# The first weight pieces asked for one row block's root later

**Profiler page.** One profiled execution on the slowest core, in us unless ns is written; L12 is line 12 of the kernel. 1 busy time (PEld: TensorE's weight loads), 2 busy tenths in 40 slices (PEclk: granted clock), 3 DMA queues, 4 the chain that ended last, 5 costly groups with the idle time before them and its releaser, 6 DMA issues.

```text
span 270.2 us, 4462 instructions; the slowest of 8 cores (264.4 to 270.2 us)
## 1 busy us (share of the span) xinstructions
PE 256.3 (95%) x1412; PEld 120.4 (45%) x1412; DVE 165.7 (61%) x273; ACT 105.0 (39%) x189; POOL 88.1 (33%) x113
## 2 busy tenths in 40 slices
PE   7879996999999999999999999999999999999990
PEld 2335543455455444444444444444444444444440
DVE  1662755367796834888757527888557316655574
ACT  2554321312744746254433443554333332222141
POOL 1589895000200298300001587000001892000011
PEclk9999998899999999999999999999999999999997
DMA  5999999999900596000001880000003400000025
GB/s 129 249 144 172 166 203 169 170 246 241 184 26 0 181 348 217 2 0 1 0 2 78 295 248 2 1 1 2 0 1 158 155 5 2 0 0 1 4 106 206
DMA packets 9337, 27.80 MB, mean 103 GB/s; under 512 B 2417, under 2 KB 3201, under 8 KB 8546
## 3 DMA queue, kind: packets, MB, share of 16 engines
q0 software_dynamic: 2720, 11.63, 23.2%
q1 hardware_dynamic: 6594, 15.88, 18.1%
HBM read 26.78 MB, written 9.24 MB: 133 GB/s over the span
## 4 chain that ended last, share of the span: by engine, by line
PE 80%; DMA 12%; DVE 2%; issue 1%; ACT 1%; POOL 1%; DVEq 0%; SPq 0%; POOLq 0%; ACTq 0%
PE pP L406 55%; PE pO L447 10%; PE pP L447 10%; DMA w_in_bf<-w_in 10%; DMA xt<-xp 3%; PE pT L382 2%; PE pW L416 1%; ACT junk L535 1%; POOL rx L880 1%; DVE xsb L694 1%; DVE xsb L684 0%; PE pP L360 0%; DVE xt L778 0%; DVE xt L770 0%; DVE sa L757 0%
## 5 line engine op out<-in xcount | busy, mean ns | idle before, releaser
L406 PE MATMUL pP<-hT,w_in_bf 128*128 128x512 bf16 x768 | 174.5, 382 | 3.1 <-DMA w_in_bf<-w_in 2.4
L406 PEld LDWEIGHTS pP<-hT,w_in_bf 128*128 128x128 bf16 x768 | 73.9, 98 | 89.1 <-issue 5.5
L535 ACT ACTIVATE junk<-xt 128x1025 bf16<-128x1025 f32 (+1 forms) x33 | 34.9, 1059 | 44.6 <-DVE xt L770 37.4
L880 POOL TENSOR_TENSOR rh<-ssh,neghalf 128x1 f32<-128x1 f32 (+1 forms) x17 | 9.3, 547 | 107.0 <-ACT junk L535 105.8
L880 POOL TENSOR_TENSOR rx<-ssx,neghalf 128x1 f32<-128x1 f32 (+1 forms) x17 | 10.2, 604 | 61.9 <-ACT junk L535 61.9
L447 PE MATMUL pP<-w_out_bf,mix 128*128 128x512 bf16 x128 | 29.3, 379 | 0.0
L447 PE MATMUL pO<-w_out_bf,mix 128*128 128x512 bf16 x128 | 29.1, 379 | 0.0
L613 ACT ACTIVATE A<-cu_ext,consts_sb 128x512 f32<-128x512 f32 x16 | 11.6, 722 | 44.3 <-DVE cu_ext L739 41.9
L786 DVE SCALAR_TENSOR_TENSOR xt<-xt,rh,fgb 128x1024 f32<-128x1024 f32 (+1 forms) x16 | 22.7, 1419 | 3.9 <-POOL rh L880 3.9
L910 POOL TENSOR_TENSOR s2buf<-v_ext 128x526 f32<-128x526 f32 (+3 forms) x16 | 22.6, 1410 | 2.3 <-POOL s4buf L910 0.5
L750 DVE SCALAR_TENSOR_TENSOR A<-cu_ext,consts_sb,A 128x512 f32<-128x512 f32 x16 | 12.0, 751 | 14.9 <-ACT A L613 14.9
(11 more groups left out here) (91 smaller groups left out, 207.6 us busy)
## 6 DMA issues: line engine op xcount, KB each, us to landing
yp<-xt SPq DMA_DIRECT2D x15, 512.0 KB, 2.9
xt<-xp SPq DMA_DIRECT2D x12, 512.0 KB, 5.2
w_in_bf<-w_in POOLq DMA_DIRECT2D x4, 1024.0 KB, 28.4
xt<-xp POOLq DMA_DIRECT2D x4, 512.0 KB, 28.1
w_out_bf<-w_out POOLq DMA_DIRECT2D x2, 1024.0 KB, 34.3
w_in_bf<-w_in POOLq DMA_DIRECT2D x4, 256.0 KB, 7.0
w_in_bf<-w_in POOLq DMA_DIRECT2D x2, 512.0 KB, 10.4
fgb<-fg POOLq DMA_DIRECT2D x1, 512.0 KB, 39.1
```

The source lines that it names most:

```text
L406: ins = t.matmul(bank[:, 0:n], lhsT=w_in[:, off + kc * width:off + kc * width + 128], rhs=hT_of(b)[:, kc, 0:n], start=(kc == 0), stop=(kc ...
L535: t.activation(out=junk[0:m, 0:D + 1], in_=with_eps(gs), func=AF.Square, scale=1.0 / ROOT_D, accum_out=dst[0:m, gs:gs + 1]).then_inc(a_sq. ...
L880: t.tensor_tensor(out=dst[0:m, gs:gs + 1], in0=src[0:m, gs:gs + 1], in1=neghalf[0:m, :], op=ALU.pow).then_inc(done.up(gs), 1)
```

**Old kernel.**

| what | before |
|---|---|
| median of 3 runs | 268.11 us (266.86 to 271.52) |
| the profiled execution | 271.85 us, its span 270.2 us (core 5) |
| spans of the eight cores | 264.4 to 270.2 us |
| TensorE busy | 256.3 us, 95% |
| idle ahead of L406's matmuls, of that until w_in landed | 3.1 us, 2.4 us |
| DMA read and written | 26.78 MB, 9.24 MB |

**Reference program.**

```python
def _rmsnorm(x, g):
    xf = x.astype(jnp.float32)
    r = lax.rsqrt(jnp.mean(xf * xf, axis=-1, keepdims=True) + EPS)
    return (xf * r).astype(x.dtype) * g

def _mixer(h, conv_buf, pool_buf, n_past, w_in, conv_w, pool_w, pool_scale, w_out):
    proj = jnp.einsum('bsd,de->bse', h, w_in)          # 1024 -> 3072
    b_g, c_g, u, z_a, v, z_b = jnp.split(...)
    cu = c_g * u
    up = jnp.concatenate([conv_buf.astype(cu.dtype), cu], axis=1)
    yc = conv_w[0] * up[:, 0:s]
    for k in range(1, CONV_W):
        yc = yc + conv_w[k] * up[:, k:k + s]
    y_a = b_g * yc * jax.nn.silu(z_a)
    ...
    pooled = (mean - v.astype(jnp.float32)).astype(v.dtype)   # means over the last 2, 4, 8, 16 rows
    pooled = jnp.einsum('bsgc,gcd->bsgd', pooled, pool_w).reshape(bsz, s, D_POOL)
    y_b = pooled * pool_scale * jax.nn.silu(z_b)
    y = jnp.einsum('bse,ed->bsd', jnp.concatenate([y_a, y_b], axis=-1), w_out)
    ...
# hp = hp + yp, hs = hs + ys, then _rmsnorm(.., final_g)
```

**Patch.** The roots of row blocks 1, 2 and 3 each move ahead of the weight requests that they stood behind. The first request now stands behind the root of row block 1 (before: 0), the second behind that of row block 2 (before: 1), the third and all others behind that of row block 3 (before: the third and fourth behind that of row block 2). The order of the requests among themselves is the same.

```diff
             pool.wait_ge(p_id.sem, p_id.n("half"))
             rstd("x", 0)
+            rstd("x", 1)
             w_piece(0)
-            rstd("x", 1)
+            rstd("x", 2)
             w_piece(1)
-            rstd("x", 2)
+            rstd("x", 3)
             w_piece(2)
             w_piece(3)
-            rstd("x", 3)
             w_piece(4)
             w_piece(5)
             w_piece(6)
```

**After the run.** The kernel now needs 1.0% more time.

The changed kernel took 271.73 us (median, 271.3 to 272.38), the kernel before beside it 268.67 us (266.86 to 271.52). The ratio is 1.0102, 95% interval 1.0066 to 1.0139: slower by 1.0%, about 2.7 us.

The account below looks back on a forecast made before the run. The prediction took the slowest core to be bound by waiting for weights, with the DMA engines as good as full; 268.1 us plus 0.5 us of later weight stream gave 268.6 us, range 266.0 to 271.0 us.

Parts of the forecast that it names:

- 0.5 us of the 3.0 us, as the engines are otherwise full: Weight stream: of the first request's 3.0 us delay, only 0.5 us, while engines fall empty between tokens and weights, delays the end.
- The later early pieces move less.: Early weight requests after the first: waiting for the roots of 12.39 and 14.96 us, they move by less than 3.0 us.
- Token rows 2 and 3 land about 1 us sooner.: Token loads at the start: less traffic, about 1 us gained (a third of 3.0 us), starting first projections earlier on some cores.
- The piece that lands at 45.33 us sets the end.: Weight piece asked for at 19.31 us, releasing TensorE at 45.33 us: its landing sets the end; bytes ahead stay the same.
- The way to 273.9 us: Strongest opposing case: stream late by 3.0 us plus 2.8 us at clock 0.86, from 268.1; slower by over 2% had chance 0.04.
- After that TensorE runs densely.: TensorE after the piece landing at 45.33 us and ten microseconds at clock 0.86: runs densely, so that landing sets the end.

**Why the prediction was wrong.**

The prediction gave 268.6 us (266.0 to 271.0), a change of +0.5 us. Measured were 271.73 us against 268.67 us, a ratio of 1.0102. The direction and the kind of mechanism (a later weight stream) were right. The size was not, and the prediction looked at the wrong request.

**The main cause.** GpSimd works its list in order. With the change the second to fourth weight requests stand behind the roots of token row blocks 2 and 3, and these roots come late on some cores. Until then the DMA engines have hardly any weights to move. On core 1, the slowest after, their share between 14 and 17 us was 0.21, where it had been 1.02, and GpSimd's queue had moved 0.49 instead of 0.94 MB by 20 us, while SyncE's queue with the token rows moved the same 2.40 MB. By 17 us only the first piece of 256 KB had moved; the second was asked for at 14.99 us and began to move at 17.75 us. The missing 0.45 MB, at the 165 GB/s that the engines moved from 20 to 30 us before, are 2.7 us of stream (my estimate). TensorE's second pooling map (that of j=1 in the first block) started 2.97 us later there (48.81 instead of 45.84 us). From that map to the end a core takes 220.9 to 221.4 us in every profile, so nothing gives it back.

The runs on the chip single the requests out. Moving the first request alone cost 0.26% (0.04 to 0.49), the second alone 0.70% (0.43 to 0.98), all but the first 1.10% (0.64 to 1.56), against 1.02% for the whole change. With the changed kernel's second to fourth requests put directly behind its late first one, 0.44% (0.14 to 0.73) was left.

**The step that failed: "0.5 us of the 3.0 us, as the engines are otherwise full".** The prediction read that the first request moves by 3.0 us, and let 0.5 us of it reach the weight stream, because the engines' share was near 1. For the first request alone that was about right: moving it alone cost 0.26%, some 0.7 us. GpSimd's queue moved its first bytes at 11.0 to 12.0 us before, though asked at 6.9 to 8.3 us, and at 10.75 to 12.0 us after. But the term had to stand for all the moved requests, and for the others the reason fails: a share near 1 was measured while requests lay in the queue, and says nothing of the time when they are no longer there. On core 1 the shares from 11 to 14, 14 to 17 and 17 to 20 us were 0.91, 0.21 and 0.66, so 3 x (0.09 + 0.79 + 0.34) = 3.7 us were empty; on core 5 also 3.7 us, on core 3 only 0.4 us. The term of 0.5 us was mis-sized on just the cores that set the time: on core 1, 2.97 us reached the second pooling map.

The Trainium skill ("DMA: Bandwidth & Descriptors", section "Anatomy of one DMA — SWDGE (gpsimd) path") says that DMA engines do not wait on semaphores, that such a wait is held by the sequencer that issues the transfer, and that the engines just consume their queues. This case's trace agrees: between 14 and 17 us on core 1, while later requests stood behind the roots, the engines' share was 0.21.

**"The later early pieces move less."** They moved more. On core 1 the first request went from 8.16 to 10.76 us (2.6 us), the second from 10.71 to 14.99 us (4.3 us). I read the times of the roots from one core of one execution, core 5, where row block 2 came early (its sum of squares began at 11.09 us); on core 1 it began at 12.45 us, and at 13.17 us after. The prediction did not ask how far the cores differ.

**"Token rows 2 and 3 land about 1 us sooner."** Averaged over the cores, the sum of squares of row block 2 began at 10.73 instead of 10.96 us, of row block 3 at 12.88 instead of 13.20 us, and the first projection at 17.72 instead of 17.96 us. The gain is 0.2 to 0.3 us. There was little traffic to make way: before, no core moved any weights from 8 to 11 us. Even a start 0.9 us sooner, in the run that moved all requests but the first, ended as waits of 2.35 us on average for weights.

The Trainium skill's same page (section "Queues, rings and completion order") has each DMA engine take turns between the queues that have work, packet by packet. The trace does not show this from 8 to 11 us before: on core 1 SyncE's queue moved 0.87 MB and GpSimd's nothing, though its first request was made at 8.16 us. Why the weights did not move sooner was not found.

**"The piece that lands at 45.33 us sets the end."** The prediction took the chain of waits of one core, which ran through the piece of j=1. That was core 5 of the longest execution before, and the clock was part of its lateness: behind a wait of 2.17 us, the first 16 matmuls took 3.79 us where the granted clock was 0.86 from 46 to 56 us, on core 1 after 2.12 us where it was 1.00. The pieces of the two chains, core 5 before and core 1 after:

```profile
45.47 3.79 PE pP L406 x16
```

```profile
46.85 2.12 PE pP L406 x16
```

The seven other cores waited 0 to 1.2 us for weights. After, every core waited 1.2 to 3.0 us, and on cores 1 and 5 the longest wait was for the seventh piece (u, c, z_A and b for j=0), and ended at 38.45 and 38.63 us, not for the eighth, that of j=1, which the prediction had named.

**The way to 273.9 us.** It had the stream late by 3.0 us and 2.8 us more from a low clock. The second pooling map of core 1 was indeed 2.97 us later, but not because of the first request's 3.0 us, so that agreement is luck; and the clock stayed at 1.00 on all cores from 8 to 56 us, in spite of waits of up to 1.8 us.

**"After that TensorE runs densely."** Right: the constant 220.9 to 221.4 us show it.

**Not settled.** Neither the missing share nor the missing bytes turn into time one to one. With the first request alone moved, core 5 lacked about 1.7 us between 11 and 20 us and its waits for weights were still only 0.2 us. On core 2 of the changed kernel the share stayed between 0.95 and 1.04 from 8 to 20 us, and yet GpSimd's queue moved 0.91 instead of 1.33 MB by 20 us and the second pooling map came 2.27 us later (46.13 instead of 43.86 us). Core 5 left aside for its clock before, every core whose map came later had 0.19 to 0.46 MB fewer weights by 20 us, and core 3, with 0.04 MB fewer, lost no time. Late weights, and not the empty engines alone, are thus what the cores that lost time have in common. When the same engines were kept busy with 608 KB of other data, the time came back only to 271.03 us, and on three cores the first projection then waited 1.2 to 1.9 us for the first piece; this run does not separate the empty engines from the late requests. Why row block 2 lands late on some cores, in both kernels, was not found.

**What to carry to other kernels.**

A request in an in-order list inherits every wait ahead of it: before putting a load behind a wait, look at when that wait ends on the slowest core, not on the profiled one or on average. A DMA share near 1 shows that requests were queued, not that the transfer can be asked for later at no cost, and it is no measure of bytes. Here the time of a request counted for little while its queue did not move yet, and for much once the queue had run out. A stream that TensorE uses almost as fast as it lands should never run out of requests. Find a point after which the time is constant, here the second pooling map, and compare kernels by when each core passes it.

**What the runs showed of the hardware that was not expected.**

GpSimd's queue did not move a byte from 8 to 11 us on any core of the kernel before, though asked at 6.9 to 8.3 us, while SyncE's queue moved 0.75 to 0.87 MB a core. With the first request alone made 2.6 us later on average, the stream began only 0.6 us later.

The token loads hardly gained from an empty weight queue: row block 2 came at 12.64 us (start of its sum of squares) on core 5 after, in whose stretches from 8 to 14 us the DMA share was only 0.81 and 0.75, and at 11.09 us on the same core before, with shares of 0.96 and 1.09.

The bytes of the two queues are also not counted at one rate: at a share around 1, core 1 before moved 291 GB/s from 8 to 11 us, with token rows alone, and 113 GB/s at a share of 0.95 from 17 to 20 us, with GpSimd's converting transfers alone. The count is of bytes written: the ten pieces add up to 6,144 KB, while w_in has 1024 x 3072 float32 values, twice as much. So some 226 GB/s were read (my estimate), and most of the difference is in the count.
